# Moving the projection of one layer's memory from the attention to behind the output panels of the mixer

## The diff under test

In the order of the weights the second memory's panels move behind the output panels. TensorE takes the first memory in the attention in half parts cut once more by token tile (`halved`), and the second memory in such pieces around the norm's sums. The last output panel goes through its two half parts one after the other and no longer bank by bank. The places of the splits in ScalarE's and VectorE's programs change with that, and VectorE empties the second memory's banks behind the residual.

```diff
@@ -295,8 +295,9 @@
     for layer in range(2):
         if layer:
             plan += sum([by_tokens(("qkv_c",), T["w_qkv_c"][0], n, n + 512) for n in (1024, 0, 512)], [])
-            plan += sum([by_tokens(("mem_kv", l), T["mem_w_kv_2"][l], 0, 512) for l in range(2)], [])
+            plan += by_tokens(("mem_kv", 0), T["mem_w_kv_2"][0], 0, 512)
             plan += deep(("o_c",), T["w_o_c"][0], range(0, DC, 2))
+            plan += by_tokens(("mem_kv", 1), T["mem_w_kv_2"][1], 0, 512)
         plan += by_features(("up", layer), T["w_up"][layer], 0, DFF1)
         plan += by_pairs(("down", layer), T["w_down"][layer], DFF1 // P)
         plan += deep(("ple", layer), T["w_ple"][layer], [0]) + by_pairs(("ple_gate", layer), T["w_ple_gate"][layer], DC)
@@ -598,12 +599,12 @@
     return [k.banks.fill((st, "out", i), hold=True) for i in range(4)]
 
 
-def tensor_deep_panel(k, st, held, x, c0, key, ready, first, last, between=iter(())):
+def tensor_deep_panel(k, st, held, x, c0, key, ready, first, last, between=iter(()), by_bank=True):
 
 
     n = k.w.first_part[k.w.take(key)]
     k.E.wait_ge(*ready)
-    for b, i in [(b, i) for b in range(DC) for i in range(2)] if last else [(b, i) for i in range(2) for b in range(DC)]:
+    for b, i in [(b, i) for b in range(DC) for i in range(2)] if last and by_bank else [(b, i) for i in range(2) for b in range(DC)]:
         if b == 0:
             k.E.wait_ge(*k.s.weight_low.at(n + i))
         w = k.w.halves(n + i)
@@ -1939,22 +1940,20 @@
 
 
 
-HIGH_SPLITS = (0, 2, 3, 4, 5, 6, 7, 8)
-LOW_SPLITS = (0, 0, 3, 4, 5, 6, 7, 8)
-
-
-def tensor_memory_projected(k):
-
-    parts = itertools.chain(*[tensor_token_parts(k, ("mem", l), ("mem_kv", l), k.mem.memT[l], 0, 512) for l in range(2)])
+SPLIT_AHEAD = (0, 1, 1, 2, 2, 3, 3, 4)
+
+
+def tensor_memory_projected(k, l):
+
+    parts = tensor_token_parts(k, ("mem", l), ("mem_kv", l), k.mem.memT[l], 0, 512, True)
     next(parts)
-    for _ in parts:
-        yield
+    return parts
 
 
 def scalar_memory_projected(k):
 
     n = k.w.first(("mem_kv", 0, 0, 0))
-    for upto in HIGH_SPLITS:
+    for upto in SPLIT_AHEAD:
         scalar_split(k, n + upto)
         yield
 
@@ -1962,7 +1961,7 @@
 def vector_memory_projected(k):
 
     n = k.w.first(("mem_kv", 0, 0, 0))
-    for upto in LOW_SPLITS:
+    for upto in SPLIT_AHEAD:
         vector_split(k, n + upto)
         yield
 
@@ -2006,9 +2005,9 @@
 class Attention:
 
 
-    def __init__(self, st, m, groups, slots, key, out, copies_by_scalar=False, late=()):
+    def __init__(self, st, m, groups, slots, key, out, copies_by_scalar=False, late=(), by_bank=True):
         self.st, self.m, self.groups, self.slots, self.key, self.out, self.copies_by_scalar = st, m, groups, slots, key, out, copies_by_scalar
-        self.late = late
+        self.late, self.by_bank = late, by_bank
         self.slot = []
         for n, g in enumerate(groups):
             self.slot.append(self.slot[-1] if g.shared else n % 2)
@@ -2126,7 +2125,7 @@
         _, j, k0 = g.out
         ready = k.banks.was_read(((st, "out T", n), "T", 0))
         amid = last_turned() if n == len(a.groups) - 2 else iter(())
-        tensor_deep_panel(k, st, held, a.out, a.out_chunk(n), a.key + (k0, 0), ready, j == 0, n == len(a.groups) - 1, amid)
+        tensor_deep_panel(k, st, held, a.out, a.out_chunk(n), a.key + (k0, 0), ready, j == 0, n == len(a.groups) - 1, amid, a.by_bank)
 
     def last_turned():
 
@@ -2341,7 +2340,7 @@
         out = m.mixed[:, :, kv * 256:(kv + 1) * 256]
         groups.append(Group(3, P, in_pairs, CHD ** -0.5, True, lambda hh, u, kv=kv: m.proj[:, u, 1280 + kv * 64:1280 + (kv + 1) * 64],
                             (out, kv, 2 * kv), mask=k.const("window_neg"), sink=k.row(1, "sinks")[:, kv * 4:kv * 4 + 4], key_block=lambda c: 2))
-    return Attention("c", m, groups, 4, ("o_c",), m.hT)
+    return Attention("c", m, groups, 4, ("o_c",), m.hT, by_bank=False)
 
 
 def tensor_mixer_c(k):
@@ -2365,9 +2364,15 @@
         q = lambda c, t: m.proj[:, t, kv * 256 + c * P:kv * 256 + (c + 1) * P]
         tensor_transposes(k, ("c", "qk", kv, 0), [q(c, t) for c in range(2) for t in range(NT)])
         tensor_transposes(k, ("c", "qk", kv, 2), [m.k2[:, kv % 2, t, :] for t in range(NT)])
-    tensor_attention(k, a, prepare, tensor_memory_projected(k))
+    tensor_attention(k, a, prepare, tensor_memory_projected(k, 0))
+    meanwhile = tensor_memory_projected(k, 1)
+    next(meanwhile)
     tensor_sums_by_token(k, ("c", "post"))
+    for _ in range(2):
+        next(meanwhile)
     tensor_along_tokens(k, ("c", "post"), k.c.post_inv)
+    for _ in meanwhile:
+        pass
 
 
 def scalar_mixer_c(k):
@@ -2385,13 +2390,16 @@
             scalar_memory_turned(k)
     scalar_attention(k, k.attention_c, between=scalar_memory_projected(k))
     k.A.activation(m.post_inv, k.ones[:, 0:NT], ACT.Sqrt).then_inc(*k.s.root("c post begun"))
+    memory = k.w.first(("mem_kv", 1, 0, 0))
+    scalar_split(k, memory - 1)
     for p in range(4):
         scalar_out_squares(k, "c", p, b_o)
-    first = k.w.first(("up", 1, 0, 0))
-    scalar_split(k, first - 1)
+    scalar_split(k, memory)
     scalar_sums_root(k, ("c", "post"), m.post_inv)
-    scalar_split(k, first)
-    for p in range(4):
+    scalar_split(k, memory + 2)
+    scalar_residual(k, ("ff1", 1), 0, "c", k.hT, ff1_gain(k, 1))
+    scalar_split(k, memory + 3)
+    for p in range(1, 4):
         scalar_residual(k, ("ff1", 1), p, "c", k.hT, ff1_gain(k, 1))
 
 
@@ -2436,17 +2444,20 @@
     def first(n):
         if n == 1:
             turned_heads(512, 8, 512, (1,))
-        if n in (1, 3):
-            vector_memory_evacuated(k, n // 2)
+        if n == 3:
+            vector_memory_evacuated(k, 0)
 
     def finish(n, bank, rden, key):
         vector_scaled(k, k.attention_c.groups[n].out[0], bank, rden, k.banks.read(key))
     vector_attention(k, k.attention_c, finish, None, vector_memory_projected(k), first=first)
     b_o = k.cols[:, COLS["b_o"]:COLS["b_o"] + DC]
+    memory = k.w.first(("mem_kv", 1, 0, 0))
+    vector_split(k, memory - 1)
     for p in range(4):
         vector_out_gained(k, "c", p, m.u, post_gain(k, 1, 0), b_o)
-    up = k.w.first(("up", 1, 0, 0))
-    vector_add_post(k, "c", m, ("ff1", 1), k.hT, ff1_gain(k, 1), vector_splits(k, up - 1, up))
+    vector_split(k, memory)
+    vector_add_post(k, "c", m, ("ff1", 1), k.hT, ff1_gain(k, 1), vector_splits(k, memory + 2, memory + 3))
+    vector_memory_evacuated(k, 1)
     vector_pairs_added(k, ("ff1", 1))
 
 
@@ -3094,6 +3105,7 @@
     gpsimd_mixer_c(k)
     k.G.wait_ge(*s.residual.at(("c", 3)))
     gpsimd_rows(k, 2)
+    k.G.wait_ge(*s.products.at((("mem", 1), 0, NT - 1)))
     gpsimd_embedding(k, 1)
     gpsimd_feed_forward_1(k, 1)
     k.G.wait_ge(*k.banks.was_read((("m2", 0), "out", 3)))
```

## What the kernel has to compute

```python
def mixer_c(hn, pos, w_qkv, b_qkv, sinks, w_o, b_o):      # 16 heads of 64, 4 key heads
    ...
    return o.astype(hn.dtype) @ w_o + b_o

def first_block(...):
    ...
        h = h + rmsnorm(mix, gains[1])
        hn = rmsnorm(h, gains[2])
        ff = jnp.square(jax.nn.relu(hn @ w_up[layer])) @ w_down[layer]

def second_block(...):                                     # for each layer l
        mem_kv = _rms_norm(mem, mem_norm[l]) @ mem_w_kv[l] # (256 x 1024) @ (1024 x 512)
```

## The kernel as it stood

| what | value |
|---|---|
| median time | 1478.38 us |
| the profiled execution's own time, its span | 1475.51 us, 1474.2 us |
| TensorE matmul busy | 1432.6 us (97%) |
| VectorE busy, ScalarE busy | 976.7 us (66%), 773.2 us (52%) |
| share of the chain that ended last: TensorE, VectorE, ScalarE | 71%, 16%, 8% |
| granted TensorE clock, mean | 0.992 of full speed |

### Its profile

The page is one execution under the profiler, slowest core; times in us unless marked ns, Lnnn a source line. Parts: engine busy times, 40 slices in busy tenths (PEclk is TensorE's granted clock), DMA queues, the critical chain, the costliest instruction groups (busy, mean ns, idle before and its releaser), DMA issues.

```text
span 1474.2 us, 26111 instructions
## 1 busy us (share of the span) xinstructions
PE 1432.6 (97%) x10908; PEld 1355.6 (92%) x10908; DVE 976.7 (66%) x1487; ACT 773.2 (52%) x1219; POOL 110.4 (7%) x100
## 2 busy tenths in 40 slices
PE   7999989999999989999999999999999999999999
PEld 6989989999997889999998789999998788999999
DVE  5566567655589767654485765877756675677763
ACT  6653444444376544443366766544445776544442
POOL 0004211100001001110000000011100000011100
PEclk9999999999999989999999999999999999999999
DMA  8541246555564245655554222555565412355553
GB/s 263 151 132 59 87 143 191 181 194 179 172 201 143 93 126 187 193 180 189 183 172 158 98 86 86 173 185 183 173 199 189 152 60 85 126 171 187 175 179 108
DMA packets 186574, 228.21 MB, mean 155 GB/s; under 512 B 5964, under 2 KB 161228, under 8 KB 186456
## 3 DMA queue, kind: packets, MB, share of 16 engines
q1 hardware_dynamic: 185448, 221.75, 47.1%
q0 software_dynamic: 1008, 4.77, 0.9%
HBM read 225.46 MB, written 1.05 MB: 154 GB/s over the span
## 4 chain that ended last, share of the span: by engine, by line
PE 71%; DVE 16%; ACT 8%; issue 3%; POOL 0%; DMA 0%; ACTq 0%; DVEq 0%; SPq 0%; POOLq 0%
PE bank L496 20%; PE bank L498 19%; PE bank L497 19%; DVE weights_low L787 7%; ACT weights_high L685 4%; PE bank L504 2%; PE bank L1007 2%; DVE cv L3016 2%; PE bank L2107 2%; PE bank L2085 2%; DVE cv L3013 1%; ACT S L2184 1%; DVE pad L3003 1%; DVE cv L3022 1%; ACT S L2174 1%
## 5 line engine op out<-in xcount | busy, mean ns | idle before, releaser
L787 DVE TENSOR_TENSOR weights_low<-weights_raw,weights_high 128x1024 fp32r<-128x1024 f32 (+2 forms) x421 | 507.2, 1225 | 275.7 <-ACT weights_high L685 275.5
L685 ACT CAST weights_high<-weights_raw 128x1024 fp32r<-128x1024 f32 (+2 forms) x421 | 425.7, 1034 | 260.3 <-PE bank L498 259.3
L496 PE MATMUL bank<-hT_high,weights_high 128*128 128x256 f32 x1640 | 467.2, 285 | 14.0 <-DVE weights_low L787 7.4
L497 PE MATMUL bank<-hT_low,weights_high 128*128 128x256 f32 x1640 | 461.3, 281 | 0.0
L498 PE MATMUL bank<-hT_high,weights_low 128*128 128x256 f32 x1640 | 460.7, 281 | 0.0
L496 PEld LDWEIGHTS bank<-hT_high,weights_high 128*128 128x128 f32 x1640 | 311.0, 190 | 20.7 <-issue 15.0
L498 PEld LDWEIGHTS bank<-hT_high,weights_low 128*128 128x128 f32 x1640 | 311.0, 190 | 0.2
L497 PEld LDWEIGHTS bank<-hT_low,weights_high 128*128 128x128 f32 x1640 | 310.6, 189 | 0.3
L496 PE MATMUL bank<-aT_high,weights_high 128*128 128x256 f32 x864 | 242.0, 280 | 0.3 <-DVE weights_low L787 0.3
L498 PE MATMUL bank<-aT_high,weights_low 128*128 128x256 f32 x864 | 241.1, 279 | 0.0
L497 PE MATMUL bank<-aT_low,weights_high 128*128 128x256 f32 x864 | 241.1, 279 | 0.0
(11 more groups left out here) (427 smaller groups left out, 1830.6 us busy)
## 6 DMA issues: line engine op xcount, KB each, us to landing
weights_raw<-in_w_up SPq DMA_DIRECT2D x32, 1024.0 KB, 5.4
weights_raw<-in_w_down SPq DMA_DIRECT2D x32, 1024.0 KB, 5.0
weights_raw<-in_ffn_w_gate SPq DMA_DIRECT2D x22, 1024.0 KB, 5.4
weights_raw<-in_ffn_w_up SPq DMA_DIRECT2D x22, 1024.0 KB, 5.4
weights_raw<-in_w_in SPq DMA_DIRECT2D x20, 1024.0 KB, 5.0
weights_raw<-in_w_in_ab SPq DMA_DIRECT2D x16, 1024.0 KB, 5.9
weights_raw<-in_ffn_w_down SPq DMA_DIRECT2D x16, 1024.0 KB, 5.2
weights_raw<-in_w_o SPq DMA_DIRECT2D x10, 1024.0 KB, 5.0
```

Of the source, the lines that this page charges most:

```text
L496: k.E.matmul(out, xh, wh, start=first, stop=False)
L497: k.E.matmul(out, xh, wl, start=False, stop=False)
L685: k.A.copy(w.halves(n)[0], w.raw_part(n)).then_inc(*k.s.weight_high(n))
L787: k.V.tensor_tensor(low, w.raw_part(n), high.bitcast(F32), ALU.subtract).then_inc(*k.s.weight_low(n))
```

## Timing with the edit

Slower: a run takes 1.4% more time than it did.

The kernel after takes 1497.28 us (median of four runs, 1491.04 to 1500.78). The kernel before, with one further run beside them, takes 1478.06 us. The ratio is 1.0137 with a 95% interval of 1.0111 to 1.0163: about 20 us slower. A later series of the same two kernels gave 1495.08 us against 1474.09 us, ratio 1.0134 (1.0105 to 1.0163).

A forecast was written before the change was run, and what follows sets the result against it. TensorE was taken to pace the attention, VectorE close behind, and the late fourth split to decide the end. An 18 us loss less 8 us returned gave 10 us slower, 1488.5 us, range 1481 to 1494.

The forecast's parts named there:

- the stand's end: First feed-forward product: after nine matmuls TensorE stands for the fourth half part until some 27.5 us after the output panels.
- VectorE's stretch between the third and the fourth part: End of the mixer: six residual additions, six low parts, two evictions and two sums of squares, about 11 us of VectorE.
- The attention returns 8 us: Mixer's attention: taking out one memory's 48 matmuls shortens it by 8 us, as VectorE then paces some steps.
- The bound of 11.2 us: Mixer's attention: 48 matmuls of one memory at 0.23 us each, the most that taking them out can return.
- The memory's matmuls don't fit in the gap: Behind the output panels: eleven us of matmuls overfill an 8 us gap; product begins some 14.5 us after, costing about 4 us.
- The end loses 18 us: Last output matmul through the first feed-forward product: the late fourth split makes this end 18 us longer.
- the sum of the touched stretch, 18 - 8 = 10 us: Whole kernel: the end's 18 us loss less the attention's 8 us return, 10 us slower, 1488.5 us.
- The strongest way to the other side: Attention returns all 11 us and VectorE's faster residual leaves a stall of 4 us or less, giving 1476 us.

## Afterwards

### Why the prediction was right in its mechanism and short in its size

**The main cause of the measured outcome: the fourth half part of the first feed-forward product's weights is split too late.** TensorE does nine matmuls of that product and stands 11.83 us for it. With this split alone put back behind the third, the changed kernel took 1477.2 us, 1.0019 of the kernel before (0.9995 to 1.0042), instead of 1.0137. With the late split alone in the old kernel, that kernel became 1.0075 slower, with a stand of 9.34 us. The prediction named this split and this wait: the mixer's last listed split reaches only the third part, and the fourth comes behind VectorE's residual. It put the stand's end at 27.5 us after the last output matmul; it came at 29.2 us (555.98 less 526.83). VectorE's stretch between the third and the fourth part, put at 11 us, took 10.5 us up to the end of its sums of squares.

**The attention returns 8 us.** In the first profile it returned 6.9 us: 95.7 instead of 102.5 us up to the last output matmul. The bound of 11.2 us, the length of the matmuls taken out, held, and so did the reason to stay under it, that other engines then pace some steps: TensorE stood idle for 4.9 us of that stretch, up from 1.4.

**The memory's matmuls don't fit in the gap.** They push the start of the feed-forward product to 15.3 us behind the last output matmul (14.5 predicted, 8.2 before). What the prediction did not have is the wait ahead of them: the first memory matmul stood 1.49 us until VectorE had emptied an output bank. The length of the matmuls is only part of the delay: with two of every three left out the product still began at 12.8 us, in a run where the norm's root came 6.3 us behind the last output matmul, against 4.0 us before. With the late split in place the matmuls cost little of their own: with 7.5 us of them left out, the stretch became only 0.8 us shorter. With the split put back it shows: from the last output matmul to the feed-forward root it is then 8.1 us more than before (32.2 against 24.1 us), although the mean granted clock there was 1.00 instead of 0.79, and the 6.9 us of the attention just about pay for it. So even the repaired change does not come out faster than the kernel before.

**The end loses 18 us.** From the last output matmul to the feed-forward root it lost 19.6 us: the stand and the start were each somewhat later than put. In the first profile the touched stretch is 12.8 us longer instead of 10, within the range.

**The step that failed is the last one: the sum of the touched stretch, 18 - 8 = 10 us, was taken for the whole, with the low clock at nothing everywhere but behind the stand.** The rest of the program was counted as unchanged and the attention as running at full clock, and the range ended at 1494 us. The measured ratio is worth 20 us. What came on top of the touched stretch in the first profile is 8.5 us between the feed-forward root and the end (919.2 instead of 910.7 us), where the instructions and waits are the same but the granted clock is at half in three places. One such place, some 7 us long, cost 3.2 us. Two later profiles of the changed kernel had one and four such places there, and this part took 912.2 and 919.5 us. Both also had one inside the mixer's attention, which then returned 3.8 and 2.3 us instead of 6.9, so the touched stretch itself lost 15.4 and 17.5 us. The one profile of the kernel before had none in either part.

Over six further executions the changed kernel had a mean granted clock of 0.981 to 0.989, the old one 0.987 to 0.995. That a half-clock place costs time is shown. That such places make up all of the difference is not, because code that the change does not touch also scatters by 3.4 us at full clock. Why they come more often with this kernel stays open: filling the stand with 90 matmuls left three of them in the second block, and the old kernel with the late split alone had three as well. The kernel with the split put back had two, and a mean clock of 0.985 to 0.995 over ten executions, which its end of the mixer, at full clock, helps to lift. One profile of each is too few to tie them to the split.

**The strongest way to the other side** wanted the attention to return all 11 us and the stand to be 4 us or less. Neither came: 6.9 us and 11.83 us.

### What to carry to other kernels

Where weights pass through a queue of slots and every engine's splits are listed up to a number, moving panels shifts every number behind them. After such a change, count for the next consumer which part its first product needs last and where each engine's program comes to it: here it was one part beyond the last listed split, and it waited behind all of VectorE's residual. And moving work out of a stretch that is full on TensorE returns less than its matmuls (6.9 of 11.2 us), while a gap of 8 us that already holds a norm's chain does not take 11 us for nothing.

### What the runs showed of the hardware that was not expected

The granted clock of TensorE falls in the same short places of the second block's attentions in some executions of one unchanged kernel and not in others. Ahead of the first such place TensorE waited 0.59 and 0.25 us in the kernel after and 0.59 and 0.24 us in the kernel before; after it one ran at 0.50 of full speed, 1.2 GHz (865.0 to 871.5 us), and the other at 1.00, 2.4 GHz. This stretch cost 3.2 us. The Trainium skill's page "TensorE: Matmul & The Clock Gate", in Part 1, says that the gate knows only two settings, half and full rate; the windows agree, with 0.50 and 1.00 wherever a stretch lies wholly on one side.

The second surprise is a scatter at full granted clock. In the first block's first feed-forward part the kernel before got through 257 matmuls in 30 us and the kernel after through 267, both fully busy and at 1.00, in code that the change does not touch. The windows, of the kernel before:

```profile
313.00:343.00 30.00, 30.00 (x257) 30.00 (x256) 18.20 (x34) 11.31 (x12) 0.00 (x0) 1.00 0.60 197
```

and of the kernel after:

```profile
310.70:340.70 30.00, 30.00 (x267) 30.00 (x267) 18.60 (x35) 12.07 (x12) 0.00 (x0) 1.00 0.62 202
```

Over that feed-forward part it makes 3.4 us (170.5 against 173.9 us between the roots of its two norms, 220.42 to 390.90 and 222.75 to 396.64 us), and the profile with the split put back shows the same two values in the other order of the two layers. What sets it is open. A single profile of this program can thus differ by several microseconds where nothing was changed, which is why the touched stretch was read between its own first and last instruction.
